# First attention, heads 1 to 7: the score products regrouped, with rows of the operands moved by DMA inside SBUF

## The chip, the cores and the metric

The kernel runs on 1 core of one Trainium2 chip. The metric is the device time of one launch in microseconds (us). The kernel before takes 2406.16 us, the median of 3 runs (2404.14 to 2409.37).

## What is computed

Two blocks follow each other. The first (`first_block`, two layers) is the one that matters here: RMS norm, an input projection, latent attention with 8 heads over 1024 positions, a Fourier branch, two gated projections and an output projection. The second (`second_block`) has a sparse attention and a state-space branch, and is not touched. The part that the change works on is the product of queries and keys:

```python
    def one_block(q_blk):
        sc = jnp.einsum('bhqd,bhkd->bhqk', q_blk, k).astype(jnp.float32) * scale
        p = jax.nn.softmax(sc, axis=-1)
        return jnp.einsum('bhqk,bhkd->bhqd', p.astype(v.dtype), v)
...
    q = jnp.concatenate([q[..., :QK_NOPE_DIM], _apply_rope(q[..., QK_NOPE_DIM:], cos, sin)], axis=-1)
    k = jnp.concatenate([k[..., :QK_NOPE_DIM], _apply_rope(k[..., QK_NOPE_DIM:], cos, sin)], axis=-1)
```

The head dimension d, over which the product contracts, is 96: 64 without rotation (NOPE) and 32 with it (ROPE).

## The kernel before, in words

**Precision.** TensorE is fed with values in a rounded format (fp32r). To keep more of fp32, an operand x is split into a rounded part ("hi") and the rest ("lo"), and a product becomes three: hi by hi, hi by lo, lo by hi.

**Units.** The attention of a layer runs in 64 units u: head h = u // 8, and 128 queries, block t = u % 8. The scores of a unit are 128 by 1024 fp32 in two neighbouring banks of PSUM (banks 0 and 1 for even u, 2 and 3 for odd u), so each product is issued for two halves n of 512 keys: 6 products of 128 by 512 (`scores`, L732). The operands hold the head dimension on the 128 partitions, 96 rows used and 32 of zeros: `qkT[h % 2]` is (qh, kh), `qkT_lo[h % 2]` is (ql, kl), each 128 by 1024, so heads take turns in two sets of buffers. R3aR holds the hi tiles, WR the lo ones.

**One step u of TensorE** (the loop at the end of the attention): `scores(u + 1)`; if u is even, `pv_pair(u - 1)`, the products of the probabilities of two units with the values (32 products of 64 columns, L756); if u stands in `QK_TURNS`, one `qk_turn` (4 transposes, L564, of one half of q or k of a coming head, into bank 7); then `p_turn(u)`, 8 transposes of the probabilities into banks 4 and 5. DVE takes in its step u the maximum of the scores (`negm`, L2282), then the copies of the transposed probabilities of unit u - 1 (L2290, L2291 or L2295), and, if a turn stood in step u - 1, `qk_rest` (L2265), which computes the lo part and frees bank 7. ACT computes the exponentials (L1591) and, in the step of a turn, the hi part (`qk_copy`, L1561). Every engine has its order written out by hand, and they meet in semaphores: `free[b]` counts the releases of bank b, `full[b]` its fillings.

**Turns.** Head h is turned in four turns i: the two halves of q, then the two of k. For h from 2 on they stand in steps 8(h-1) - 1, + 1, + 3 and + 5; for head 1 in steps 1, 2, 3 and 5; head 0 is turned before the loop. Bank 7 is one bank, so a turn waits until the `qk_rest` of the turn before has released it.

**SP**, the queue that issues nearly all DMAs, loads the weights of the coming stages (`chunk`). In the attention it issues nothing: it waits for `s_o`, the end of the attention, before chunk 5.

Of the kernel before, what the change touches and what calls it, by code (L numbers as in the profile page):

```python
# [10 lines left out]
F32 = mybir.dt.float32  # L11
# [89 lines left out]
def qk_steps(h):  # L101
    return [1, 2, 3, 5] if h == 1 else [NT * (h - 1) + n for n in (-1, 1, 3, 5)]
# [11 lines left out]
IDX_EVICT = [(2, 0, 6), (2, 1, 7), (0, 0, 2), (1, 0, 4), (0, 1, 3), (1, 1, 5)]  # L114


def turn_bank(h, i):
    return 4 + i if h == 0 else 7
# [50 lines left out]
def build(nc, a, out):  # L169

    with ExitStack() as ctx:
        def sb(name, shape, dt=F32):
            return ctx.enter_context(nc.sbuf_tensor(name, shape, dt))
# [7 lines left out]
        def sem(name):  # L181
            return ctx.enter_context(nc.semaphore(name))
# [15 lines left out]
        u_mid = sb("u_mid", [P, FG, P])  # L198
# [51 lines left out]
        qkT_lo = [[qk_lo[:, i, :], qk_lo[:, 2 + i, :]] for i in range(2)]  # L250
        oT = R2a
# [34 lines left out]
        def flat(t):  # L286
            return t[:, :, :].rearrange("p a b -> p (a b)")
# [41 lines left out]
        CT = flat(u_mid).rearrange("p (i q c) -> p i q c", i=2, q=NPAIR)  # L329
# [93 lines left out]
        s_qkT = sem("qkT_rounded")  # L423
        s_nm = sem("neg_max_ready")
# [127 lines left out]
        def _(pe):  # L552
# [46 lines left out]
            for l in range(L):  # L599
# [119 lines left out]
                def scores(u):  # L719
                    h, t = u // NT, u % NT  # L720
                    b = 2 * (u % 2)
                    if u < 2:
                        pe.wait_ge(free[b + 1], bk.count(b + 1))
                    begin(b)
                    if t == 0:
                        for i in range(4):
                            if h == 0 or i == 3:
                                pe.wait_ge(free[4 + i], bk.count(4 + i))
                    (qh, kh), (ql, kl) = qkT[h % 2], qkT_lo[h % 2]
                    for n in range(2):  # L730
                        for i, (x, y) in enumerate(((qh, kh), (qh, kl), (ql, kh))):
                            mm = pe.matmul(PS[:, b + n, :], x[:, t * P:(t + 1) * P],  # L732
                                           y[:, n * 512:(n + 1) * 512], start=(i == 0), stop=(i == 2))
                    mm.then_inc(full[b], 1)
# [517 lines left out]
        def _(sp):  # L1252
# [63 lines left out]

            sp.wait_ge(s_init, 3)
            parameters(0)
            for l in range(L):
# [11 lines left out]
                for i in range(2, 5):  # L1331
                    chunk(l, i)
                sp.wait_ge(s_o, l + 1)
# [1715 lines left out]
```

## Time and profile before

The profiled execution took 2408.83 us; the span from its first to its last instruction is 2407.0 us, so 1.8 us lie outside.

| what | value |
|---|---|
| median of the runs | 2406.16 us |
| profiled execution, its span | 2408.83 us, 2407.0 us |
| TensorE busy (PE) | 2334.2 us, 97% |
| weight loads of TensorE (PEld) | 1777.2 us, 74% |
| VectorE (DVE) busy | 1314.7 us, 55% |
| ScalarE (ACT) busy | 943.4 us, 39% |
| GpSimd (POOL) busy | 409.5 us, 17% |
| first attention, layer 0 and layer 1 | about 188 to 405 us and 1019 to 1236 us |
| TensorE clock granted, mean | 0.99 |

Spans of matmuls in the profile overlap, since they are pipelined: what a product costs is the distance from its start to the start of the next one, not its printed duration. A line of a timeline gathers instructions of one line of code that follow each other (x4 is four of them); its first number is the start of the first.

### The profile page before, as it was taken

The numbers are of one execution on the slowest core, as the hardware profiler recorded it, in microseconds if no ns is written. First come the engines' busy times: TensorE is split into PE (matmuls) and PEld (weight loads), VectorE is DVE, ScalarE is ACT, GpSimd is POOL, SyncE is SP. The second block draws the span as 40 slices with busy tenths as digits, with TensorE's granted clock in tenths as the row PEclk, the third lists the DMA queues.
The fourth block names the chain that finished last, engine by engine and source line by source line (L and its number), as shares of the span: only waits on it lengthen the run. The fifth ranks groups of instructions, "written<-read, shape, count | busy, mean of one in ns | idle before, by whom it ended". The sixth has DMA issues, their size and how long they took to land.

```text
span 2407.0 us, 32363 instructions
## 1 busy us (share of the span) xinstructions
PE 2334.2 (97%) x12937; PEld 1777.2 (74%) x12937; DVE 1314.7 (55%) x2232; ACT 943.4 (39%) x1689; POOL 409.5 (17%) x614
## 2 busy tenths in 40 slices
PE   7999999999999999999999999999989999999998
PEld 7887888888777898788878887778755554745554
DVE  5567777242214365577763322336678856447644
ACT  6345556131113243355551311141354548822231
POOL 0034220000000001333100000000148952401011
PEclk9999999999999999999999999999999999999999
DMA  6010001222113210100021222224101011200000
GB/s 220 31 53 1 1 1 37 63 53 53 37 43 140 72 71 31 53 1 2 1 71 27 53 53 53 62 105 150 36 1 45 1 45 45 101 22 27 27 18 35
DMA packets 106645, 116.92 MB, mean 49 GB/s; under 512 B 20832, under 2 KB 78912, under 8 KB 106496
## 3 DMA queue, kind: packets, MB, share of 16 engines
q1 hardware_dynamic: 106208, 113.81, 15.2%
q8 instruction: 103, 1.69, 0.3%
q10 hardware_dynamic: 288, 1.05, 0.1%
q14 instruction: 46, 0.38, 0.1%
HBM read 96.82 MB, written 16.84 MB: 47 GB/s over the span
## 4 chain that ended last, share of the span: by engine, by line
PE 90%; DVE 5%; ACT 2%; issue 1%; POOL 1%; DMA 0%; SPq 0%; DVEq 0%; ACTq 0%
PE PS L732 8%; PE PS L792 7%; PE PS L795 7%; PE PS L798 7%; PE PS L564 7%; PE PS L756 5%; PE PS L950 5%; PE PS L1204 4%; PE PS L845 2%; PE PS L1173 2%; PE PS L1151 2%; PE PS L838 2%; PE PS L841 2%; PE PS L842 2%; PE PS L617 1%; PE PS L619 1%
## 5 line engine op out<-in xcount | busy, mean ns | idle before, releaser
L795 PE MATMUL PS<-hLo,R2bR 128*128 128x512 f32 x768 | 299.0, 389 | 0.0
L792 PE MATMUL PS<-hHi,R2bR 128*128 128x512 f32 x752 | 293.3, 390 | 0.0
L798 PE MATMUL PS<-hHi,R2bR 128*128 128x512 f32 x752 | 292.7, 389 | 0.0
L2303 DVE TENSOR_TENSOR R2bR<-W,R2bR 128x1024 fp32r<-128x1024 f32 x48 | 57.5, 1222 | 267.3 <-ACT R2bR L1575 267.3
L1642 ACT ACTIVATE R3a<-PS,pT 128x512 f32<-128x512 f32 x64 | 42.3, 688 | 403.6 <-PE PS L798 403.5
L1591 ACT ACTIVATE R2b<-PS,negm 128x1024 f32<-128x1024 f32 x128 | 142.6, 1114 | 62.3 <-DVE negm L2282 62.2
L950 PE MATMUL PS<-hT,W 128*128 128x512 f32 x384 | 166.0, 593 | 0.7 <-ACT R L1742 0.7
L795 PEld LDWEIGHTS PS<-hLo,R2bR 128*128 128x128 f32 x768 | 144.3, 188 | 29.5
L2282 DVE TENSOR_REDUCE negm<-PS 128x1 f32<-128x1024 f32 x128 | 156.5, 1222 | 17.0 <-PE PS L732 16.3
L792 PEld LDWEIGHTS PS<-hHi,R2bR 128*128 128x128 f32 x752 | 141.4, 188 | 30.1 <-issue 0.5
L798 PEld LDWEIGHTS PS<-hHi,R2bR 128*128 128x128 f32 x752 | 141.3, 188 | 29.6
L950 PEld LDWEIGHTS PS<-hT,W 128*128 128x128 f32 x384 | 72.5, 190 | 90.9 <-issue 90.8
L756 PEld LDWEIGHTS PS<-R2b,R 128*64 128x64 f32 x2048 | 111.4, 137 | 24.7 <-issue 20.0
L2763 POOL TENSOR_TENSOR R3a<-R3b 128x1024 f32<-128x1024 f32 x2 | 4.8, 2404 | 733.4 <-DVE R3b L2197 733.4
L756 PE MATMUL PS<-R2b,R 128*64 128x128 f32 x2048 | 126.9, 277 | 2.3 <-ACT R2b L1584 2.3
L564 PE MATMUL PS<-identR,R2bR 128*128 128x128 f32 x1100 | 120.4, 252 | 2.6 <-DVE R2b L2290 1.8
L564 PEld LDWEIGHTS PS<-identR,R2bR 128*128 128x128 f32 x1100 | 103.0, 141 | 17.7 <-issue 11.5
L732 PE MATMUL PS<-R3aR 128*128 128x512 f32 x256 | 111.2, 434 | 3.8 <-DVE WR L2265 3.8
L2818 POOL TENSOR_TENSOR R3b<-rt,kpe 128x448 f32<-128x448 f32 x8 | 8.5, 1059 | 558.7 <-ACT u_mid L1715 558.5
L732 PE MATMUL PS<-R3aR,WR 128*128 128x512 f32 x256 | 102.3, 399 | 0.0
L732 PE MATMUL PS<-WR,R3aR 128*128 128x512 f32 x256 | 101.9, 398 | 0.0
L1204 PE MATMUL PS<-W,R 128*128 128x512 f32 x224 | 100.8, 593 | 0.0
(495 smaller groups left out, 5314.3 us busy)
## 6 DMA issues: line engine op xcount, KB each, us to landing
W<-in_w_in SPq DMA_DIRECT2D x10, 2048.0 KB, 8.3
W<-in_w_in SPq DMA_DIRECT2D x33, 512.0 KB, 4.3
W<-in_w_out SPq DMA_DIRECT2D x6, 2048.0 KB, 7.8
xres<-R SPq DMA_DIRECT2D x2, 4096.0 KB, 15.3
R<-xres SPq DMA_DIRECT2D x2, 4096.0 KB, 18.4
W<-in_w_in SPq DMA_DIRECT2D x4, 1024.0 KB, 6.5
R3a<-rsums SPq DMA_DIRECT2D x16, 256.0 KB, 5.5
W<-in_w_attn_proj SPq DMA_DIRECT2D x16, 256.0 KB, 5.8
```

The costliest lines, as they stand in the source:

```text
L564: return pe.transpose(o.bitcast(F32R), x, identR[:, :])
L732: mm = pe.matmul(PS[:, b + n, :], x[:, t * P:(t + 1) * P], y[:, n * 512:(n + 1) * 512], start=(i == 0), stop=(i == 2))
L756: mm = pe.matmul(PS[e * VD:(e + 1) * VD, 6, at_], v_tok[:, k, h, :], PT[e][:, k * P:(k + 1) * P], start=(k == 0), stop=(k == 7))
L792: mm = pe.matmul(o, wHi[c % 2][:, k, :], hi, start=(k == 0), stop=False)
L795: mm = pe.matmul(o, wHi[c % 2][:, k, :], hLo[:, k, ns], start=False, stop=False)
L798: mm = pe.matmul(o, wLo[c % 2][:, k, :], hi, start=False, stop=(k == 7))
L838: mm = pe.matmul(o, wh, yHi[j][:, ns], start=(k == 0), stop=False)
L950: mm = pe.matmul(o, wz[:, k, m * P:(m + 1) * P], xT[:, k, n * 512:(n + 1) * 512], start=(k == 0), stop=(k == 7))
L1204: mm = pe.matmul(o, mix[:, k, t * P:(t + 1) * P], wo[:, k, :], start=(k == 0), stop=(k == 7))
L1591: act.activation(Pb[u % 2], PS[:, b:b + 2, :].rearrange("p a c -> p (a c)"), ACT.Exp, bias=negm[:, u:u + 1], accum_out=rsum[:, u:u + 1]).t ...
L2282: dve.tensor_reduce(negm[:, u:u + 1], PS[:, b:b + 2, :].rearrange("p a c -> p (a c)"), AX.X, ALU.max, negate=True).then_inc(s_nm, 1)
L2303: dve.tensor_tensor(wLo[c % 2], w, wHi[c % 2].bitcast(F32), ALU.subtract).then_inc(s_wlo, 1)
```

## The change

From head 1 on the lo and hi rows are packed so that two products over 128 rows and one over 32 rows compute what three did. With q and k split into NOPE (64 rows) and ROPE (32 rows):

- product 1: q rows are NOPE hi, ROPE hi, ROPE lo; k rows are NOPE hi, ROPE hi, ROPE hi again
- product 2: q rows are NOPE hi, NOPE lo; k rows are NOPE lo, NOPE hi
- product 3, 32 rows: q ROPE hi by k ROPE lo. Its operands stand once for each half n, in rows 64(h%2) + 32n to + 32 of `qC` and `kC`, so that the two halves use different rows of the array.

So the six instructions of a unit stay six: four of 128 rows, two of 32 rows. The rows get to their places by 15 DMAs per head (`move_rows`), issued by SP, all inside SBUF, 32 or 64 rows of 1 to 4 KB each, in an order with waits between them; the first instruction of a head's first unit waits for all 15 (`s_moved`). The turns of k move up: for h from 2 on the four turns stand in steps - 1, + 1, + 2, + 3, for head 1 in steps 1, 2, 3, 4. Head 0 stays as it was. The new tile `kC` shares its memory with `u_mid`.

```diff
 def qk_steps(h):
-    return [1, 2, 3, 5] if h == 1 else [NT * (h - 1) + n for n in (-1, 1, 3, 5)]
+    return [1, 2, 3, 4] if h == 1 else [NT * (h - 1) + n for n in (-1, 1, 2, 3)]
...
+MOVES = 15
+def c_rows(h, n):
+    return slice(64 * (h % 2) + 32 * n, 64 * (h % 2) + 32 * n + 32)
...
-                    for n in range(2):
-                        for i, (x, y) in enumerate(((qh, kh), (qh, kl), (ql, kh))):
-                            mm = pe.matmul(PS[:, b + n, :], x[:, t * P:(t + 1) * P],
-                                           y[:, n * 512:(n + 1) * 512], start=(i == 0), stop=(i == 2))
+                    if h == 0:
...
+                    else:
+                        if t == 0:
+                            pe.wait_ge(s_moved, 16 * MOVES * (l * (H - 1) + h))
+                        for i, (x, y) in enumerate(((qh, kh), (ql, kl))):
+                            for n in range(2):
+                                pe.matmul(PS[:, b + n, :], x[:, ts_], y[:, n * 512:(n + 1) * 512],
+                                          start=(i == 0), stop=False)
+                        q_rope = qC[max(0, t // 2 - 1)]
+                        at_ = slice(t % 4 * P, (t % 4 + 1) * P) if t < 4 else slice(t % 2 * P, (t % 2 + 1) * P)
+                        for n in range(2):
+                            r = c_rows(h, n)
+                            mm = pe.matmul(PS[:, b + n, :], q_rope[r, at_], kC[r, :], start=False, stop=True)
                     mm.then_inc(full[b], 1)
...
+            def move_rows(l, h):
+                (qh, kh), (ql, kl) = qkT[h % 2], qkT_lo[h % 2]
+                moved = MOVES * (l * (H - 1) + h - 1)
+                bk.take(7)
+                bk.take(7)
+                sp.wait_ge(free[7], bk.count(7))
+                move(qh[QK:P, :], ql[NOPE:QK, :]).then_inc(s_moved, 16)
+                for n in range(2):
+                    r = c_rows(h, n)
+                    move(qC[0][r, :], qh[NOPE:QK, 0:512]).then_inc(s_moved, 16)
+                    move(qC[1][r, :], qh[NOPE:QK, 512:768]).then_inc(s_moved, 16)
+                    move(qC[2][r, :], qh[NOPE:QK, 768:1024]).then_inc(s_moved, 16)
+                sp.wait_ge(s_moved, 16 * (moved + 7))
+                move(ql[NOPE:P, :], ql[0:NOPE, :]).then_inc(s_moved, 16)
+                sp.wait_ge(s_moved, 16 * (moved + 8))
+                move(ql[0:NOPE, :], qh[0:NOPE, :]).then_inc(s_moved, 16)
+                for n in range(2):
+                    ns = slice(512 * n, 512 * n + 512)
+                    bk.take(7)
+                    sp.wait_ge(free[7], bk.count(7))
+                    move(kh[QK:P, ns], kh[NOPE:QK, ns]).then_inc(s_moved, 16)
+                    move(kC[c_rows(h, n), :], kl[NOPE:QK, ns]).then_inc(s_moved, 16)
+                    sp.wait_ge(s_moved, 16 * (moved + 11 + 3 * n))
+                    move(kl[NOPE:P, ns], kh[0:NOPE, ns]).then_inc(s_moved, 16)
...
                 for i in range(2, 5):
                     chunk(l, i)
...
+                for h in range(1, H):
+                    move_rows(l, h)
```

How the instructions stand: TensorE, attention of layer 0, before. `identR,uHi` x4 is a turn of q or k, `identR,R2bR` x8 a turn of the probabilities, L756 the products with the values; the six rows of L732 are the scores of a unit.

```order
L564 MATMUL PS<-identR,uHi 128x128 x4
L564 MATMUL PS<-identR,R2bR 128x128 x8
L732 MATMUL PS<-R3aR 128x512
L732 MATMUL PS<-WR,R3aR 128x512
L732 MATMUL PS<-R3aR,WR 128x512
L732 MATMUL PS<-R3aR 128x512
L732 MATMUL PS<-WR,R3aR 128x512
L732 MATMUL PS<-R3aR,WR 128x512
L756 MATMUL PS<-R2b,R 64x128 x16
L564 MATMUL PS<-identR,R2bR 128x128 x8
L732 MATMUL PS<-R3aR 128x512
```

TensorE, after, where the turns of head 2 stand in steps 10 and 11:

```order
L574 MATMUL PS<-identR,uHi 128x128 x4
L574 MATMUL PS<-identR,R2bR 128x128 x8
L751 MATMUL PS<-R3aR 128x512 x2
L751 MATMUL PS<-WR 128x512 x2
L757 MATMUL PS<-k_rope_rest,WR 128x512 x2
L574 MATMUL PS<-identR,uHi 128x128 x4
L574 MATMUL PS<-identR,R2bR 128x128 x8
L751 MATMUL PS<-R3aR 128x512 x2
L751 MATMUL PS<-WR 128x512 x2
L757 MATMUL PS<-k_rope_rest,WR 128x512 x2
L780 MATMUL PS<-R2b,R 64x128 x16
```

The turns now stand in two steps on end, with only the scores of one unit between them, and each unit ends in a pair of 32-row products.

DVE, before, from the `qk_rest` of head 2's second turn on (R2b<-PS are copies of the turned probabilities):

```order
L2265 TENSOR_TENSOR WR<-PS,R3aR 128x512 [waits qkT_rounded,bank_full7]
L2282 TENSOR_REDUCE negm<-PS 128x1 [waits bank_full2]
L2290 COPY R2b<-PS 128x512 [waits bank_full5]
L2291 COPY R2b<-PS 128x512
L2282 TENSOR_REDUCE negm<-PS 128x1 [waits bank_full0]
L2295 COPY R2b<-PS 128x512 [waits bank_full4]
L2265 TENSOR_TENSOR WR<-PS,R3aR 128x512 [waits qkT_rounded,bank_full7]
L2282 TENSOR_REDUCE negm<-PS 128x1 [waits bank_full2]
L2290 COPY R2b<-PS 128x512 [waits bank_full5]
```

DVE, after, from the same instruction on:

```order
L2329 TENSOR_TENSOR WR<-PS,R3aR 128x512 [waits qkT_rounded,bank_full7]
L2346 TENSOR_REDUCE negm<-PS 128x1 [waits bank_full2]
L2354 COPY R2b<-PS 128x512 [waits bank_full5]
L2355 COPY R2b<-PS 128x512
L2329 TENSOR_TENSOR WR<-PS,R3aR 128x512 [waits qkT_rounded,bank_full7]
L2346 TENSOR_REDUCE negm<-PS 128x1 [waits bank_full0]
L2359 COPY R2b<-PS 128x512 [waits bank_full4]
L2329 TENSOR_TENSOR WR<-PS,R3aR 128x512 [waits qkT_rounded,bank_full7]
L2346 TENSOR_REDUCE negm<-PS 128x1 [waits bank_full2]
```

The third `qk_rest` stood behind the second maximum and copy of the next unit; now one stands in each of three steps that follow each other.

SP, after: the moves of one head. Before, SP had no instruction here.

```order
L1344 DMA R3aR<-WR 32x1024 [waits bank_free7]
L1344 DMA rtR<-R3aR 32x512
L1344 DMA WR<-R3aR 32x256 x2
L1344 DMA rtR<-R3aR 32x512
L1344 DMA WR<-R3aR 32x256 x2
L1344 DMA WR<-WR 64x1024 [waits qk_rows_moved]
L1344 DMA WR<-R3aR 64x1024 [waits qk_rows_moved]
L1344 DMA R3aR<-R3aR 32x512 [waits bank_free7]
L1344 DMA k_rope_rest<-WR 32x512
L1344 DMA WR<-R3aR 64x512 [waits qk_rows_moved]
L1344 DMA R3aR<-R3aR 32x512 [waits bank_free7]
```

Behind these stand one more k_rope_rest<-WR 32x512 and WR<-R3aR 64x512, the latter again behind a wait for `qk_rows_moved`.

## Rows read from the trace of the kernel before

**Rows 1.** Page: busy us (share) xinstructions; shares of the chain that ended last.

```profile
PE 2334.2 (97%) x12937; PEld 1777.2 (74%) x12937; DVE 1314.7 (55%) x2232; ACT 943.4 (39%) x1689; POOL 409.5 (17%) x614
...
PE 90%; DVE 5%; ACT 2%; issue 1%; POOL 1%; DMA 0%; SPq 0%; DVEq 0%; ACTq 0%
```

**Rows 2.** Windows, one head: us; busy (count) of PE, PEld, DVE, ACT, POOL; clock; DMA.

```profile
241.30:267.70 26.40, 26.40 (x259) 22.37 (x258) 21.04 (x27) 14.04 (x24) 8.93 (x11) 1.00 0.01 2
```

**Rows 3.** Timeline, two units of head 2, turns of head 3: start us, us, engine, line, operation [idle before].

```profile
250.43 0.46 PE L732 MATMUL PS<-R3aR 128*128 128x512 f32 x1
...
251.64 0.68 DVE L2265 TENSOR_TENSOR WR<-PS,R3aR 128x512 fp32r<-128x512 f32 x1
...
251.97 1.97 PE L756 MATMUL PS<-R2b,R 128*64 128x128 f32 x32
...
254.57 0.47 PE L732 MATMUL PS<-R3aR 128*128 128x512 f32 x1
...
257.00 0.47 PE L732 MATMUL PS<-R3aR 128*128 128x512 f32 x1
```

**Rows 4.** Timeline, PE: last score products of a unit, first of its 64-column products.

```profile
257.99 0.39 PE L732 MATMUL PS<-WR,R3aR 128*128 128x512 f32 x1
...
258.22 0.39 PE L732 MATMUL PS<-R3aR,WR 128*128 128x512 f32 x1
...
258.54 0.55 PE L756 MATMUL PS<-R2b,R 128*64 128x128 f32 x6
```

**Rows 5.** Timeline, PE, second block: 32-row products, four to a row of the view.

```profile
1741.53 0.51 PE L1036 MATMUL PS<-R2bR,uHi 32*128 32x512 f32 x4
...
1741.87 0.40 PE L1036 MATMUL PS<-hLo,uHi 32*128 32x512 f32 x4
...
1742.11 0.40 PE L1036 MATMUL PS<-R2bR,uHi 32*128 32x512 f32 x4
...
1742.43 0.82 PE L1047 MATMUL PS<-W,hT 128*128 128x512 f32 x1
```

**Rows 6.** Timeline, head 1's turns, and the first score products of heads 1, 3.

```profile
200.81 0.47 PE L732 MATMUL PS<-R3aR 128*128 128x512 f32 x1
...
202.22 0.68 DVE L2265 TENSOR_TENSOR WR<-PS,R3aR 128x512 fp32r<-128x512 f32 x1
...
203.04 0.51 PE L564 MATMUL PS<-identR,uHi 128*128 128x128 f32 x4 [0.62 <-DVE WR L2265]
...
208.24 0.46 PE L732 MATMUL PS<-R3aR 128*128 128x512 f32 x1
...
214.85 0.46 PE L732 MATMUL PS<-R3aR 128*128 128x512 f32 x1
...
267.72 0.47 PE L732 MATMUL PS<-R3aR 128*128 128x512 f32 x1
```

**Rows 7.** Source L1399, copies inside SBUF: ns of an issue, us to landing; DMA issues.

```profile
L1399 SPq DMA_DIRECT2D R3a<-R x32: 559/600/1153, 1836.2 to 1939.0; - x32
...
DMA to landing us min/median/max: 1.8/2.2/2.8
...
R3a<-R SPq DMA_DIRECT2D x4, 64.0 KB, 2.3
```

**Rows 8.** Timeline, SP, and source L1340: loads of 64 rows of 4 KB.

```profile
420.91 4.96 SPq L1340 DMA_DIRECT2D R3a<-rsums  x8
...
DMA to landing us min/median/max: 3.8/5.5/7.3
```

**Rows 9.** Timeline and windows: idle times of PE, and the granted clock behind.

```profile
187.93 0.54 PE L732 MATMUL PS<-R3aR 128*128 128x512 f32 x1 [1.88 <-DVE WR L2265]
...
188.20:191.60 3.40, 3.40 (x9) 2.65 (x8) 0.96 (x1) 0.00 (x0) 3.16 (x8) 0.50 0.00 0
...
1755.06 0.51 PE L1036 MATMUL PS<-R2bR,uHi 32*128 32x512 f32 x4 [2.04 <-ACT R3a L1768]
...
1757.00:1761.00 4.00, 3.81 (x20) 2.25 (x18) 3.82 (x4) 2.39 (x4) 3.84 (x5) 1.00 0.00 0
```

More of the change, by code:

```diff
@@ L197, in build @@
         dft_d = sb("dft_d", [P, 2 * P])
-        u_mid = sb("u_mid", [P, FG, P])
+        u_mid, kC = sb2("u_mid", "k_rope_rest", [P, FG * P])
+        u_mid = u_mid[:, :].rearrange("p (g c) -> p g c", g=FG)
         with nc.sbuf_tensor("signs", [P, S], mybir.dt.int8) as signs:
@@ L250, in build @@
         qkT_lo = [[qk_lo[:, i, :], qk_lo[:, 2 + i, :]] for i in range(2)]
+        qC = [x.rearrange("p a b c -> p (a b c)") for x in (rtR[:, :, :, :],)] + [WR[:, i, 4096:4352] for i in range(2)]
         oT = R2a
@@ L328, in build @@
         scr = r3b[:, 1088:1088 + 40 * NPAIR].rearrange("p (i q) -> p i q", i=40)
-        CT = flat(u_mid).rearrange("p (i q c) -> p i q c", i=2, q=NPAIR)
+        CT = u_mid.rearrange("p g c -> p (g c)").rearrange("p (i q c) -> p i q c", i=2, q=NPAIR)
         Bb = rt[:, :, :, :].rearrange("p a b c -> p (a b c)").rearrange("p (i q c) -> p i q c", i=2, q=NPAIR)
@@ L423, in build @@
         s_qkT = sem("qkT_rounded")
+        s_moved = sem("qk_rows_moved")
         s_nm = sem("neg_max_ready")
@@ L729, in scores @@
                     (qh, kh), (ql, kl) = qkT[h % 2], qkT_lo[h % 2]
-                    for n in range(2):
-                        for i, (x, y) in enumerate(((qh, kh), (qh, kl), (ql, kh))):
-                            mm = pe.matmul(PS[:, b + n, :], x[:, t * P:(t + 1) * P],
-                                           y[:, n * 512:(n + 1) * 512], start=(i == 0), stop=(i == 2))
+                    ts_ = slice(t * P, (t + 1) * P)
+                    if h == 0:
+                        for n in range(2):
+                            for i, (x, y) in enumerate(((qh, kh), (qh, kl), (ql, kh))):
+                                mm = pe.matmul(PS[:, b + n, :], x[:, ts_],
+                                               y[:, n * 512:(n + 1) * 512], start=(i == 0), stop=(i == 2))
+                    else:
[10 more added lines that the diff above has]
+                            mm = pe.matmul(PS[:, b + n, :], q_rope[r, at_], kC[r, :], start=False, stop=True)
                     mm.then_inc(full[b], 1)
@@ L1315, in chunk, with move @@
                     load(k512, a["w_out"][l, :, n0:n0 + 512].rearrange("(k p) c -> p k c", p=P))
+            bk = Banks(full, free)
+            def move(dst, src):
+                return sp.dma_start(dst.bitcast(F32), src.bitcast(F32))
+            def move_rows(l, h):
[14 more added lines that the diff above has]
+                move(ql[0:NOPE, :], qh[0:NOPE, :]).then_inc(s_moved, 16)
+                for n in range(2):
+                    ns = slice(512 * n, 512 * n + 512)
[5 more added lines that the diff above has]
+                    move(kl[NOPE:P, ns], kh[0:NOPE, ns]).then_inc(s_moved, 16)
             sp.wait_ge(s_init, 3)
@@ L1332, in _ @@
                     chunk(l, i)
+                for n in ROUND[:7]:
+                    bk.skip(n)
+                bk.take(turn_bank(0, 3))
+                for h in range(1, H):
+                    move_rows(l, h)
+                for b, n in enumerate(FIXED):
+                    bk.n[b] += n - (4 * (H - 1) + 1 if b == 7 else 0)
+                for n in ROUND[7:]:
+                    bk.skip(n)
                 sp.wait_ge(s_o, l + 1)
```

## The prediction, made before the changed kernel ran

> **What bounds the kernel now.** I read the busy shares and the chain of waits first: TensorE is busy 97% of the span and holds 90% of the chain that ended last; DVE holds 5% [rows 1]. Then the window of one head of the first attention, the only place that the change touches: in 26.4 us PE is busy all 26.4, DVE 21.0, ACT 14.0, POOL 8.9, and the DMA engines stand at 1% [rows 2]. So inside the attention time is what PE spends from start to start. Then the timeline: two units take 257.00 - 250.43 = 6.57 us, one of about 4.1 with the products with the values in it and one of about 2.4 [rows 3]. One score product follows the other in 0.23 us (257.99 to 258.22) [rows 4], so six make 1.4 us of a unit. DVE's 21.0 of 26.4 us leave room on average, but not everywhere, as head 1's turns show below.
>
> **The change: products.** There are 56 units in a layer from head 1 on, 112 in both. Each loses two products of 128 rows, 2 x 0.23 = 0.46 us, and gets a pair of 32 rows. The nearest rows are the 32-row products of the second block [rows 5]: four start together, so products in different rows of the array do run beside each other, and the pair should cost one slot. But the slots there are 0.34 (1741.53 to 1741.87, first), 0.24 (second) and 0.32 us (1742.11 to 1742.43, last, until full-height products go on), against 0.23: a change of the array's shape costs about 0.1 us behind the change, since the weights are then loaded in the open, and about 0.1 us at the way out. The way in costs the same: the last score product before the 64-column products keeps 258.54 - 258.22 = 0.32 us [rows 4]. A single pair is first and last at once. Where full-height transposes follow (every second unit), it costs 0.09 in + 0.34 + 0.09 out = 0.52, 0.06 more than the 0.46 removed. Where the 64-column products follow, their way in is paid already: 0.43, 0.03 less. The sum is 56 x 0.06 - 56 x 0.03 = +2 us. Bounds: if nothing is lost at the changes of shape, -112 x 0.23 = -26 us; if the pair doesn't run together, +26 more, +28 us. I take +2, since each of its terms has a row.
>
> The Trainium skill, page "TensorEngine Tiling (Array Packing)", section "Key Properties", says that tiles work independently and that a change of the tiling mode drains the engine. By the first sentence alone this edit would give 26 us; by the second it gives nothing. The rows above bear out both, with 0.1 us for each edge.
>
> **The change: turns.** For heads 2 to 7 turns now stand in three steps on end. Before, head 1 does so in steps 1, 2, 3, and its row shows what follows: the turn of step 3 starts at 203.04 after 0.62 us in which PE waits for DVE's L2265, which must release bank 7 and is queued behind two copies [rows 6]. The two units around it (200.81 to 208.24) take 7.43 us [rows 6] against 6.57 [rows 3]: 0.8 us per head. Head 1's last turn goes from step 5 to step 4, behind the products with the values, where bank 7 has long been released: nothing. POOL, at 8.9 of 26.4 us [rows 2], sees its turns earlier and has room.
>
> **The change: moves.** 15 DMAs per head stand in five waves, each waiting for the one before: seven moves; one of 256 KB; one of 256 KB with two of 64 KB; one of 128 KB with two of 64 KB; one of 128 KB. SP had no DMA there (1% [rows 2]), so no load is delayed, and the next one on its queue waits for the end of the attention anyway. But the head's first scores wait for all 15. The 32 copies of up to 64 KB inside SBUF take 0.60 us to issue, and land 1.8 to 2.8, median 2.2 us, after the start of the issue, those of 64 KB in 2.3 [rows 7]; eight loads in a row are issued in 4.96 us, 0.62 each, and the first of these 256-KB loads lands 3.8 us after its issue [rows 8]. So:
>
> - seven moves: 6 x 0.62 + 2.2 = 5.9 us
> - 256 KB: no row has it inside SBUF; between 2.3 for 64 KB and 3.8, I take the middle, 3.0
> - 256 KB + two: the last is issued 2 x 0.62 later, + 2.2 = 3.4
> - 128 KB + two: again 3.4
> - 128 KB: 2.6, between the same ends but nearer the copies
> - four wakings of SP and one of PE, at about 0.05: 0.2
>
> Together 18.5 us. Bounds: all at 0.60 and 1.8, 3.6 + 5 x 1.8 + 2 x 1.2 = 15.0 us; all at 0.62 and 3.8, 3.7 + 5 x 3.8 + 2 x 1.24 = 25.2 us.
>
> The Trainium skill, page "DMA: Bandwidth & Descriptors", section "Anatomy of one DMA — SWDGE (gpsimd) path", puts a fixed cost of about 2 us on every DMA, and the page "SBUF — State Buffer", "Door 1: The DMA port swizzle", has 64 partitions reach half of the ports; an estimate from both for a move of 256 KB is 2.0 + 1.2 = 3.2 us. The rows of this case agree with the first (1.8 to 2.8), and the sum would be 0.3 us longer.
>
> What the chain has to fit into: it starts when DVE has released the second turn of q and ends at the head's first scores. For head 3 these are 251.64 + 0.68 = 252.32 [rows 3] and 267.72 [rows 6], 15.4 us; all heads from 2 on have the same in the trace. For head 1 the second turn stands in step 2: 202.22 + 0.68 = 202.90 and 214.85 [rows 6], 11.9 us. The 0.8 us of the turns lie inside the window, so they don't count a second time where the chain is the later. Heads 2 to 7: 18.5 - 15.4 = 3.1 us late, 12 x 3.1 = 37 us in two layers. Head 1: 18.5 - 11.9 = 6.6 us, 13 us in two layers. PE has nothing to do meanwhile: the turns and transposes of its step are queued behind the waiting scores, and with them ACT's and DVE's work.
>
> **The clock.** PE then stands idle for 3.1 - 0.8 = 2.3 us per head, 6.6 at head 1. An idle time of 1.88 us has 3.4 us at half clock (0.50) behind it, one of 2.04 us stays at 1.00 [rows 9]. 3.4 us at half clock lose 1.7 us of PE's work. I take half of the 12 waits and both of head 1: 8 x 1.7 = 14 us.
>
> **Sum.** 2 + 37 + 13 + 14 = +66 us on the profiled execution's 2408.8 us, 2475 us. That execution lies 2.7 us above the median of 2406.2, which gives 2472 us.
>
> **Rivals.**
>
> A. The forecast, the chain of moves is late at every head. For it: five landings on end are near 2 us each in any row, and seven issues cost 4 us. Between chains of 16.5 and 22 us it is 2440 to 2530 us. Chance 0.70.
>
> B. The chain fits for heads 2 to 7, that is, it stays under 15.4 + 0.8 = 16.2 us. Then the turns cost 12 x 0.8 = 10 us, head 1 waits about 2 x 3.1 = 6, with 3 for the clock, and the products add 2: 21 us, 2427 us. For it: the quickest copies land in 1.8 us. Against it: those of 64 KB take 2.3 [rows 7], and the chain has moves of 128 and 256 KB. Chance 0.13.
>
> C. The chain is as slow as the upper rows, beyond 22 us: at 25.2 us heads 2 to 7 are 9.8 us late and head 1 13.3, which gives 118 + 27 us, with 24 for the clock 171 us, 2577 us. For it: the 256-KB loads of [rows 8]; against it: they read DRAM, and eight are in flight. Chance 0.10.
>
> D. Faster. A pair costs one slot and the changes of shape are hidden in this queue, -26 us, and the chain fits everywhere but head 1 (6 us); with the turns' 10 us the sum is -10 us, 2396 us. It decides at a chain of 16.2 us and a pair under 0.35 us. Against it: [rows 4] and [rows 5] show an edge at every change of shape. Chance 0.04.
>
> E. Nothing to be measured: as B, but with half of the gain of D and a chain under 13 us, 2401 to 2411 us. Chance 0.03.
>
> **The numbers.** The likeliest is A, 2472 us. 8 in 10 are held from 2424 (B inside) to 2545 us (A, and the lower half of C). About 0.2%, 5 us, is what a measurement of this kernel can tell from no change: faster 0.04, same 0.03, slower 0.93.
>
> **What would show it.** Right: in the profile after, PE's first scores of each head have a wait of 2 to 3 us, at head 1 of 6 to 7 us, put down to a DMA; SP's moves of a head span about 18 us, seven issues of 0.6 us first; two units without a wait still take 6.5 to 6.6 us; the last turn but one of each head waits about 0.6 us for DVE's `qk_rest`; stretches at half clock stand behind some of the waits; outside the attention nothing moves. Wrong: no wait at the first scores of heads 2 to 7 (the moves land sooner than the rows say), or two units in clearly under 6.4 us (the changes of shape cost less), or waits above 6 us at every head (moves of 64 rows are slow).

## The result, and the profile after

| | before | after |
|---|---|---|
| median of the runs, us | 2405.52 (2404.14 to 2409.37) | 2463.89 (2460.92 to 2466.49) |
| profiled execution: span, us | 2407.0 | 2460.8 |
| mean granted clock of TensorE | 0.990 | 0.988 |

The ratio is 1.0236, with a 95% interval of 1.022 to 1.0251: the changed kernel is slower by 58 us. The prediction was 2472 us, between 2424 and 2545.

The page of the kernel after, with the rows that answer to [rows 1], and the group of the score products over all 128 rows (columns: line, engine, operation, shapes, count, busy us, mean ns, idle time before them and what ended it):

```profile
PE 2344.3 (95%) x12937; PEld 1753.2 (71%) x12937; DVE 1312.9 (53%) x2232; ACT 940.4 (38%) x1689; POOL 409.4 (17%) x614
...
PE 77%; DVE 8%; DMA 7%; SPq 4%; issue 2%; ACT 2%; POOL 1%; DVEq 0%; ACTq 0%
...
L751 PE MATMUL PS<-R3aR 128*128 128x512 f32 x224 | 81.1, 444 | 31.6 <-DMA WR<-R3aR 31.6
```

TensorE does nothing less than before: it is busy for 10 us more. But DMA and its queue, at 0% of the chain before, now hold 11% of it, and the first score product of a head waited 31.6 us in all for a DMA. The table of waits, stretch of layer 0's attention, gives two waits of PE that matter (columns: who waited for what, total us, times, longest):

```profile
PE PS L751 <- DMA WR<-R3aR: 18.4, 7, 6.6
...
PE PS L574 <- DVE WR L2329: 4.5, 7, 0.7
```

One of each stands at every head from 1 to 7. The chain of moves of one head (head 5 of layer 0), from the timelines of DVE, SP and PE (start, duration, engine, line, operation, idle time before it):

```profile
330.23 0.68 DVE L2329 TENSOR_TENSOR WR<-PS,R3aR 128x512 fp32r<-128x512 f32 x1
...
330.94 0.51 SPq L1344 DMA_DIRECT2D R3aR<-WR  x1
...
336.51 0.50 SPq L1344 DMA_DIRECT2D WR<-WR  x1
339.36 0.49 SPq L1344 DMA_DIRECT2D WR<-R3aR  x1
...
342.87 0.50 SPq L1344 DMA_DIRECT2D WR<-R3aR  x1
...
346.48 0.50 SPq L1344 DMA_DIRECT2D WR<-R3aR  x1
...
348.81 0.47 PE L751 MATMUL PS<-R3aR 128*128 128x512 f32 x1 [1.34 <-DMA WR<-R3aR]
```

The second turn of q is released at 330.23 + 0.68 = 330.91, the scores start at 348.81: a window of 17.9 us, where it was 15.4 before. The five waves take 5.6, 2.9, 3.5, 3.6 and 2.3 us. Over the 12 heads from 2 to 7 of both layers the window is 17.5 to 19.9 us, mean 18.2; at head 1 it is 18.9 and 18.7, where it was 11.9. Layer 0 has the longer ones: four of its issues took 1.3 to 1.8 us, and two of layer 1's 1.4 and 1.5.

The line of the moves, as a whole (the second row is us from the start of an issue to its landing, answering to [rows 7]):

```profile
L1344 SPq DMA_DIRECT2D WR<-R3aR x98: 487/590/1472, 203.2 to 1258.2; - x98
...
DMA to landing us min/median/max: 1.8/2.2/3.6
```

The last turn but one, which now stands behind `qk_rest` of the turn before it (it answers to 203.04 in [rows 6]):

```profile
334.61 0.50 PE L757 MATMUL PS<-k_rope_rest,WR 32*128 32x512 f32 x2
335.76 0.52 PE L574 MATMUL PS<-identR,uHi 128*128 128x128 f32 x4 [0.65 <-DVE WR L2329]
```

Two units with the products in their new form, PE's timeline (it answers to [rows 3, 4]):

```profile
340.93 0.70 PE L751 MATMUL PS<-R3aR 128*128 128x512 f32 x2
341.47 0.63 PE L751 MATMUL PS<-WR 128*128 128x512 f32 x2
342.03 0.50 PE L757 MATMUL PS<-k_rope_rest,WR 32*128 32x512 f32 x2
342.46 0.89 PE L574 MATMUL PS<-identR,R2bR 128*128 128x128 f32 x8
343.18 0.70 PE L751 MATMUL PS<-R3aR 128*128 128x512 f32 x2
...
344.27 0.50 PE L757 MATMUL PS<-k_rope_rest,WR 32*128 32x512 f32 x2
344.70 1.97 PE L780 MATMUL PS<-R2b,R 128*64 128x128 f32 x32
```

The pair of 32 rows keeps PE for 0.43 us, whichever product follows.

And the clock, in windows (us from the start; length; busy and count of PE, PEld, DVE, ACT, POOL; granted clock; DMA share and GB/s). The first row begins inside the wait of 6.56 us at head 1 and reaches 6.4 us beyond it, the second lies behind the wait of 2.60 us at head 2, the third behind one of 1.83 us at head 6; the last two are whole heads, from first scores to first scores, answering to [rows 2]:

```profile
217.00:227.20 10.20, 6.43 (x24) 4.33 (x24) 2.47 (x3) 2.29 (x4) 0.00 (x0) 0.50 0.11 26
...
254.60:261.40 6.80, 6.80 (x36) 4.73 (x36) 3.80 (x5) 2.39 (x5) 0.00 (x0) 0.50 0.00 0
...
378.30:389.50 11.20, 11.16 (x94) 8.24 (x96) 8.74 (x13) 5.75 (x10) 0.00 (x0) 1.00 0.01 1
...
1173.50:1202.20 28.70, 27.02 (x257) 20.67 (x257) 20.97 (x28) 13.87 (x24) 8.90 (x11) 1.00 0.22 51
253.70:287.50 33.80, 29.88 (x256) 22.53 (x256) 20.99 (x27) 13.88 (x24) 8.89 (x11) 0.90 0.19 44
```

Only four heads have such a stretch at 0.50, which is 1.2 GHz: heads 1, 2 and 3 of layer 0 and head 1 of layer 1. The bookkeeping of the attention, from its first score product to the end of its last product with the values: it is 57.4 us longer in both layers (217.5 to 250.6 and 216.9 to 241.2), the rest of the span 3.6 us shorter. Late scores make 12 x (18.2 - 15.4) = 34 us, and 18.9 + 18.7 - 2 x 11.9 = 14 us at head 1. Outside the window, from the scores to the release of the second turn, a head takes 11.15 to 11.2 us at full clock, against 11.0 to 11.1 before (1.5 us in all), and 13.8 to 14.0 with a stretch at 0.50, 2.7 us more: 11 us at four heads. That is 60 us, 3 more than there is to explain. 2.4 of them come back at the start: from the first score product of a layer to the release of head 1's second turn the kernel before took 15.0 and 15.3 us, with a stretch at 0.50 in each layer, and the changed kernel 13.9 us in both, with none. In layer 0 TensorE had waited 1.88 us there before [rows 9] and 1.89 us now:

```profile
187.94 0.47 PE L744 MATMUL PS<-R3aR 128*128 128x512 f32 x1 [1.89 <-DVE WR L2329]
...
188.20:191.60 3.40, 2.74 (x12) 1.89 (x11) 1.85 (x2) 0.73 (x1) 3.23 (x7) 1.00 0.00 0
```

### The profile page after: what moved, and what is told of

Same layout as the page of the kernel before. It is cut to its first block, busy times and chain, and to the rows that moved or that the text cites. A ratio compares the mean times of both kernels' runs of the same rounds, so it can differ in the third digit from the quotient of the medians.

```text
span 2460.8 us, 32573 instructions
## 1 busy us (share of the span) xinstructions
PE 2344.3 (95%) x12937; PEld 1753.2 (71%) x12937; DVE 1312.9 (53%) x2232; ACT 940.4 (38%) x1689; POOL 409.4 (17%) x614
## 3 DMA queue, kind: packets, MB, share of 16 engines
q1 hardware_dynamic: 118080, 134.01, 18.2%
## 4 chain that ended last, share of the span: by engine, by line
PE 77%; DVE 8%; DMA 7%; SPq 4%; issue 2%; ACT 2%; POOL 1%; DVEq 0%; ACTq 0%
PE PS L816 7%; PE PS L819 7%; PE PS L822 7%; PE PS L974 4%; PE PS L1228 4%; SPq L1344 3%; PE PS L574 3%; DMA k_rope_rest<-WR 3%; PE PS L869 2%; DMA WR<-R3aR 2%; PE PS L1197 2%; PE PS L1175 2%; PE PS L751 2%; PE PS L780 2%; PE PS L862 2%
## 5 line engine op out<-in xcount | busy, mean ns | idle before, releaser
L780 PEld LDWEIGHTS PS<-R2b,R 128*64 128x64 f32 x2048 | 113.5, 140 | 19.1 <-issue 11.2
L574 PEld LDWEIGHTS PS<-identR,R2bR 128*128 128x128 f32 x1100 | 103.6, 142 | 20.6 <-issue 13.3
L751 PE MATMUL PS<-R3aR 128*128 128x512 f32 x224 | 81.1, 444 | 31.6 <-DMA WR<-R3aR 31.6
L1625 ACT ACTIVATE R3aR<-PS 128x512 fp32r<-128x512 f32 x64 | 37.9, 598 | 144.9 <-PE PS L574 144.9
L2745 DVE COPY hT<-PS 128x512 f32<-128x512 f32 (+3 forms) x64 | 37.7, 589 | 94.4 <-PE PS L574 94.4
## 6 DMA issues: line engine op xcount, KB each, us to landing
R<-xres SPq DMA_DIRECT2D x2, 4096.0 KB, 18.2
```

What stands on the lines that cost most here:

```text
L574: return pe.transpose(o.bitcast(F32R), x, identR[:, :])
L751: pe.matmul(PS[:, b + n, :], x[:, ts_], y[:, n * 512:(n + 1) * 512], start=(i == 0), stop=False)
L780: mm = pe.matmul(PS[e * VD:(e + 1) * VD, 6, at_], v_tok[:, k, h, :], PT[e][:, k * P:(k + 1) * P], start=(k == 0), stop=(k == 7))
```

## The experiments

**One part alone: the turns.** The kernel before, with the new steps of the turns and nothing else. The theory: this costs one wait of 0.8 us per head. The rival: DVE has room, nothing happens.

```
 def qk_steps(h):
-    return [1, 2, 3, 5] if h == 1 else [NT * (h - 1) + n for n in (-1, 1, 3, 5)]
+    return [1, 2, 3, 4] if h == 1 else [NT * (h - 1) + n for n in (-1, 1, 2, 3)]
```

> The kernel before with the new steps of the turns and nothing else. My theory: bank 7 is one bank, and the turn of the third step on end waits about 0.6 us for DVE's qk_rest at each of heads 2 to 7, 0.8 us with what follows, 12 heads in two layers: +10 us on the kernel before, 2415 us. The rival, that DVE's 20% of free time takes the turns up: within 2 us of the kernel before.

Measured: 2419.06 us, ratio 1.0056 (1.0039 to 1.0073), 12.5 us over the kernel before on the same chip, where 10 were expected. PE's timeline of this kernel, first the wait, then a unit of the old form for comparison with the one above:

```profile
258.85 0.51 PE L564 MATMUL PS<-identR,uHi 128*128 128x128 f32 x4 [0.61 <-DVE WR L2265]
...
264.06 0.46 PE L732 MATMUL PS<-R3aR 128*128 128x512 f32 x1
...
265.51 0.81 PE L564 MATMUL PS<-identR,R2bR 128*128 128x128 f32 x8
266.16 0.47 PE L732 MATMUL PS<-R3aR 128*128 128x512 f32 x1
```

The window from the second turn's release to the scores is 16.3 us at heads 2 to 6, 16.9 at head 7, 12.2 at head 1. So the turns cost 0.9 us per head, near what the theory has, 1.4 to 1.5 at head 7 and some 0.25 at head 1, where the prediction had nothing.

**One part alone: the products.** The changed kernel without the moves, without the wait for them and with the old steps. The products over 128 rows read what lies in the tiles, and those of 32 rows read rows of `qh` and `kl`: the regrouping of the rows is left out, so the scores are other numbers, and only the time is of use. The same holds for the kernel behind it.

```
-                            mm = pe.matmul(PS[:, b + n, :], q_rope[r, at_], kC[r, :], start=False, stop=True)
+                            mm = pe.matmul(PS[:, b + n, :], qh[r, ts_], kl[r, n * 512:(n + 1) * 512], start=False, stop=True)
...
-                for h in range(1, H):
-                    move_rows(l, h)
```

> The changed kernel without its moves, without the wait for them, and with the old steps of the turns; the 32-row products read rows of qh and kl where they lie, so the scores of heads 1 to 7 are not the reference's. What is left is the change of the products. My theory: a pair of 32-row products costs one slot and about 0.1 us at each edge, +0.1 us where transposes follow (56 units) and -0.03 us where 64-column products follow (56 units): +4 us on the kernel before, 2410 us, no wait at the first scores of a head. Rival one, no cost at the edges: -26 us, 2380 us. Rival two, the change costs by its products and not by its moves: most of the 58 us stay, 2450 us or more.

Measured: 2412.29 us, ratio 1.0017 (1.0006 to 1.0028), 5.7 us slower; 4 were expected. No gain, and by the median a little more loss than the 2 us of the prediction, though the interval, 1.4 to 6.7 us, doesn't exclude these. The trace gives the larger number: a head from 2 on takes 26.86 us where it took 26.48 before, which makes 14 x 0.38 = 5.3 us. Its timeline has the same pair as the changed kernel's:

```profile
256.47 0.50 PE L755 MATMUL PS<-WR,R3aR 32*128 32x512 f32 x2
256.90 0.54 PE L574 MATMUL PS<-identR,uHi 128*128 128x128 f32 x4
```

**The pair in one place of the array.** As before, but both products of 32 rows use the same 32 rows, so that they can't run beside each other. If the pair in different rows did already run one after the other, nothing changes.

```
-                            r = c_rows(h, n)
+                            r = c_rows(h, 0)
```

> As e2_products_alone, but both halves of the 32-row product use the same 32 rows of the array. The scores of heads 1 to 7 are again not the reference's. If the pair in e2 runs beside each other since its rows differ, the second product here costs a slot of its own, 0.23 us in 112 units: +26 us over e2. If rows don't matter (the pair ran one behind the other, or both run together here too): same as e2.

Measured: 2437.05 us, ratio 1.0125 (1.011 to 1.014), 24.8 us over the kernel above; 112 x 0.23 = 26 was expected. In its timeline the pair keeps PE for 0.66 us instead of 0.43:

```profile
251.86 0.73 PE L755 MATMUL PS<-WR,R3aR 32*128 32x512 f32 x2
252.52 0.54 PE L574 MATMUL PS<-identR,uHi 128*128 128x128 f32 x4
```

So the pair does run side by side and saves one slot of 0.23 us; all of it is used up by the changes of shape around it.

**A shorter chain.** All parts of the change, but of the 15 moves only four are waited for one behind another; the other 11 are issued under a semaphore of their own, beside them. If the chain is what makes the scores late, the wait goes, and what is left is the sum of the two parts above.

```
-MOVES = 15
+CHAIN, SIDE = 4, 11
...
+                landed = chain(qh[QK:P, :], ql[NOPE:QK, :], 1)
+                for c in copies[:2]:
+                    side(*c)
+                landed()
+                landed = chain(ql[NOPE:P, :], ql[0:NOPE, :], 2)
+                for c in copies[2:5]:
+                    side(*c)
+                landed()
+                move(ql[0:NOPE, :], qh[0:NOPE, :]).then_inc(s_side, 16)
...
+                    landed = chain(kC[r[n], :], kl[NOPE:QK, ns], 3 + n)
+                    side(kh[QK:P, ns], kh[NOPE:QK, ns])
```

> The changed kernel with the same 15 moves, but only four of them waited for one behind another; the six copies to qC and the others are issued while those are on their way, under a semaphore of their own. By the durations of the changed kernel's trace the chain is 2.2 + 2.9 + 0.6 + 2.3 + 0.6 + 2.3 + 2.3 = about 13 us instead of 18. My theory, the head's first scores wait for the chain: no wait at heads 2 to 7 (they have 15.4 us and more), 1 to 2 us at head 1, no half clock behind; what is left is the turns (+10) and the products (+4): about 2422 us. The rival, that DMA traffic inside SBUF or the number of moves costs the time: 2464 us as the changed kernel.

Measured: 2429.65 us, ratio 1.0092 (1.0074 to 1.0111). The waits for a DMA in layer 0's attention:

```profile
PE PS L753 <- DMA WR<-R3aR: 1.2, 1, 1.2
```

That is head 1's; from head 2 on there is none, and the window is 16.3 to 16.4 us at heads 2 to 6, that of the turns alone. At head 4 (release at 282.44 + 0.68 = 283.12, scores at 299.49):

```profile
282.44 0.68 DVE L2343 TENSOR_TENSOR WR<-PS,R3aR 128x512 fp32r<-128x512 f32 x1
...
299.49 0.46 PE L753 MATMUL PS<-R3aR 128*128 128x512 f32 x1
```

The parts add up: 12.5 for the turns and 5.7 for the products, 1.2 and 2.1 for the waits of both head 1s, and 1.4 for one stretch of 3.4 us at 0.50 behind the second (12.55 us from the scores to the second turn instead of 11.2), make 22.9; measured were 23.1. The 2422 us expected were 8 too low, mostly because turns and products were put at 14 us and cost 18. So 34 of the 58 us of the changed kernel come from the length of the chain, the half clock behind its waits included.

**The old turns under the full chain.** The changed kernel with the old steps of the turns. By the prediction's working the 0.8 us of the turns lie inside the window, so that taking them away gives nothing.

```
-    return [1, 2, 3, 4] if h == 1 else [NT * (h - 1) + n for n in (-1, 1, 2, 3)]
+    return [1, 2, 3, 5] if h == 1 else [NT * (h - 1) + n for n in (-1, 1, 3, 5)]
```

> The changed kernel with the old steps of the turns, so that the moves and the products are alone. My theory: the 0.8 us of the turns lie inside the time in which TensorE would wait for the chain anyway, so that taking them out gains nothing: the last turn of k is released 13 us after the second of q, and two more moves of 2.3 us with their issues end the chain at about 18.2 us, as in the changed kernel (17.8 to 18.6). 2460 to 2470 us. The rival, that costs add up: 2464 - 12.5 = 2451 us. Another, that the turns had to move up for the chain: clearly above 2470 us.

Measured: 2491.06 us, ratio 1.0349 (1.0314 to 1.0383), 27 us **over** the changed kernel. Only the second rival, that the turns had to move up for the chain, allows such a time. The trace shows a little of it: the last turn is now released 13.0 us after the second of q instead of 7.0, and at four of the twelve heads from 2 on a move waits for it. At head 6 of layer 0 the move is issued at 382.83, when it could have gone some 0.5 us earlier:

```profile
382.13 0.68 DVE L2329 TENSOR_TENSOR WR<-PS,R3aR 128x512 fp32r<-128x512 f32 x1
...
382.83 0.51 SPq L1344 DMA_DIRECT2D R3aR<-R3aR  x1
```

That is 2 us in all. The windows of the twelve heads are 17.9 to 19.4 us, mean 18.7 against 18.2, which makes 6 of the 27 us. The rest is elsewhere: the wait at the end of the window is longer by the stall that it now lacks, and the clock follows. The four executions differ as their mean granted clocks do: 2481 and 2486 us at 0.981 and 0.979, 2496 and 2499 us at 0.971 and 0.972, the last being the one profiled. PE's timeline and windows at head 4 of layer 0 (the windows: the stretch at half clock, which begins inside the wait, and the head from there to the next):

```profile
323.23 1.19 PE L751 MATMUL PS<-R3aR 128*128 128x512 f32 x2 [3.56 <-DMA WR<-R3aR]
...
321.50:331.70 10.20, 8.47 (x38) 5.94 (x40) 3.80 (x5) 2.45 (x5) 0.00 (x0) 0.50 0.06 13
...
323.20:356.00 32.80, 30.64 (x257) 23.14 (x257) 21.07 (x27) 13.99 (x24) 8.91 (x11) 0.86 0.19 45
```

The head takes 32.8 us at a mean clock of 0.86, against 28.7 at 1.00 in the changed kernel. Eleven of the 14 heads here have a stretch of 6.8 or 10.2 us at 0.50, one has 3.4 us, two none.

**One wave more.** The changed kernel with a 16th move, a repeat of the last, waited for like the others.

```
-MOVES = 15
+MOVES = 16
...
+                sp.wait_ge(s_moved, 16 * (moved + 15))
+                move(kl[NOPE:P, ns], kh[0:NOPE, ns]).then_inc(s_moved, 16)
```

> The changed kernel with a sixteenth move per head, a repeat of the last one, waited for in its turn. If the chain sets when a head's scores start, each of 14 heads starts one landing later, 2.2 to 2.4 us: +31 to +34 us, and up to 10 us more for stretches at half clock: 2495 to 2508 us. If the scores wait for something else, or a wait has slack left: under +10 us.

Measured: 2525.07 us, ratio 1.0492 (1.0476 to 1.0507), 61 us over the changed kernel where 31 to 44 were expected. The windows grow as expected, to 19.7 to 20.6 us at most heads, some 2.1 us each. They and head 1's make 31 us of the 61. Every head here has a stretch at half clock, and from the scores to the second turn the twelve heads with a next one take 21 us more than in the changed kernel. Head 4 of layer 0, timeline and window:

```profile
330.77 1.20 PE L751 MATMUL PS<-R3aR 128*128 128x512 f32 x2 [3.31 <-DMA WR<-R3aR]
...
330.40:337.20 6.80, 6.43 (x24) 4.34 (x24) 2.48 (x3) 2.29 (x4) 0.00 (x0) 0.50 0.00 0
```

Two misses in the same direction, then, with the same suspect, the clock. The waits and the stretches occur together, which doesn't show yet that the one costs what the other is blamed for.

**The clock taken away.** The theory: half clock behind the wait makes the old turns 27 us slower than the changed kernel. The rival: the old steps hold up the units or the chain, and the clock is incidental. To tell them apart PE is given work while it waits: products whose result the first score product overwrites, put ahead of the wait. The chain of DMAs isn't touched. The same fill goes into the changed kernel.

```
                         if t == 0:
+                            for _ in range(26 if h == 1 else 8):
+                                pe.matmul(PS[:, b, :], v_tok[:, 0, 0:2, :], v_tok[:, 0, :, :], start=True, stop=True)
                             pe.wait_ge(s_moved, 16 * MOVES * (l * (H - 1) + h))
```

> The changed kernel with the old turn steps, and TensorE's wait for the moved rows filled: ahead of it come products whose result the first score product overwrites, 8 at heads 2 to 7 (8 x 0.23 us, a full product's slot, = 1.8 us of the 2.1 to 3.5 us that this wait lasts unfilled) and 26 at head 1 (6.0 us of 6.6). They stand where TensorE only waits, so they should neither delay nor hasten the chain of DMAs. Theory (the half clock behind these waits is what makes the version with the old turn steps 27 us slower than the changed kernel, 2491 against 2464): no half clock behind the first scores, the windows stay 18 to 19.5 us, and the time falls to 2445 to 2460, under the changed kernel's own. Rival (the old turns make the chain itself or the units slower, the clock is incidental): 2485 to 2500, with the windows as before.

> The changed kernel with its wait for the moved rows filled in the same way, 4 products at heads 2 to 7 (0.9 us of the 1.0 to 3.3 us) and 26 at head 1 (6.0 us of 6.6). Theory: the four stretches of half clock (10.2, 6.8 and 6.8 us in layer 0, 10.2 in layer 1), which made the work up to the second turn 2.7 us longer at four heads, shrink or go: 2464 - 11 = 2453, between 2450 and 2458. Rival (the half clock costs nothing here, because the work behind it waits for other engines anyway): 2464.

Measured: 2539.06 us (ratio 1.0548, 1.0532 to 1.0564) and 2507.93 us (1.0419, 1.0401 to 1.0436), both far too slow, and neither theory is tested: the fill was longer than the wait. `v_tok` has another type than the score products' operands, and of the second kernel's four fill products the timeline shows eight instructions, 0.4 us apart:

```profile
295.99 3.67 PE L749 MATMUL PS<-R 128*128 128x512 f32 x8
299.10 1.03 PE L753 MATMUL PS<-R3aR 128*128 128x512 f32 x2
```

Four products kept PE for 3.1 us where 0.9 was meant. With operands of the score products' own type (the previous head's q and k tiles):

```
+                                pe.matmul(PS[:, b, :], qkT[(h - 1) % 2][0][:, 0:P], qkT[(h - 1) % 2][1][:, 0:512], start=True, stop=True)
```

> As the run before with the old turn steps and a filled wait, but the fill is sized from the right operand type: there a fill product of plain float32 ran as two instructions of 0.4 us (28 to 26 us at head 1, 6.5 at the others), here the operands are the previous head's q and k tiles, the type of the score products, 0.23 us each: 8 at heads 2 to 7 = 1.8 us, 26 at head 1 = 6.0 us. Theory (the half clock behind the wait is what makes the old turn steps 27 us slower than the changed kernel): 2445 to 2460. Rival (the chain or the units themselves are slower with the old steps): 2485 to 2500.

> The changed kernel with 4 fill products at heads 2 to 7 (0.9 us of the 1.0 to 3.3 us of its wait) and 26 at head 1 (6.0 us of 6.6), of the score products' type. Theory: the four stretches of half clock shrink or go: 2464 - 11 = 2453, between 2450 and 2458. Rival (the half clock costs nothing here): 2464.

Measured: 2461.63 us for the old turns (1.0222, 1.0202 to 1.0243) and 2455.33 us for the changed kernel (1.0204, 1.0187 to 1.022). The fill, work that computes nothing, makes the first **29 us faster** and the second 8.6 us faster. The first lies 2 us above the range expected, the second inside its own (2450 to 2458); the rivals' 2485 to 2500 and 2464 are out. Head 3 of layer 0 with the old turns, timeline and window of the whole head before it:

```profile
277.50 2.08 PE L749 MATMUL PS<-R3aR 128*128 128x512 f32 x8
279.68 0.73 PE L753 MATMUL PS<-R3aR 128*128 128x512 f32 x2
...
250.70:279.70 29.00, 28.90 (x265) 21.95 (x265) 21.03 (x27) 14.00 (x24) 8.92 (x11) 1.00 0.22 51
```

The head takes 29.0 us at clock 1.00 where it took some 33 with the wait unfilled; the windows are still 17.9 to 20.0 us, mean 18.8, so neither the chain nor the old turns have become quicker: the 29 us are the clock's. In the profiled execution four heads keep a wait of 1.35 to 2.27 us with a stretch of 6.8 us at 0.50 behind it; that one is the slowest of the four, 2474 us against 2457 to 2464, and whether such stretches also hold the median above the range isn't shown. In the changed kernel with its fill the same row of head 4:

```profile
307.62 1.16 PE L749 MATMUL PS<-R3aR 128*128 128x512 f32 x4
308.93 0.73 PE L753 MATMUL PS<-R3aR 128*128 128x512 f32 x2
```

There the four stretches of half clock at the first scores have shrunk to one of 6.8 us. So the 8.6 us are about what the clock costs the changed kernel, to within one such stretch.

**The short chain with its turns spread out.** The kernel with the short chain, and the turns of heads 2 to 7 in steps -1, 1, 3, 4 instead of -1, 1, 2, 3, which takes the stall of 0.8 us away where the chain has room.

```
-    return [1, 2, 3, 4] if h == 1 else [NT * (h - 1) + n for n in (-1, 1, 2, 3)]
+    return [1, 2, 3, 4] if h == 1 else [NT * (h - 1) + n for n in (-1, 1, 3, 4)]
```

> e4_short_chain with the turns of heads 2 to 7 in steps -1, 1, 3 and 4. The turn of step 4 stands behind the products with the values, when bank 7 has been released, so the 0.8 us of the turns go at 12 heads (-10 us), while the last turn is now released about 4.5 us ahead of the head's scores and two moves on end take about 4.6: 0 to 0.5 us late per head. About 2419 us to e4's 2430. If the turns' wait wasn't what e4 still paid: 2430 us.

Measured: 2426.93 us, ratio 1.008 (1.0064 to 1.0097), 2.7 us less than with the short chain, not the 10.6 expected, and too little to tell from no change. Heads 2 to 6 have windows of 15.8 to 16.2 us (head 2 of layer 0 16.6), most of them 0.4 to 0.6 shorter. Head 7 has lost 1.9 us in each layer. The timeline there shows ACT with a long copy ahead of the exponentials, and PE waiting for these:

```profile
375.24 1.99 ACT L1643 ACTIVATE uHi<-hT 128x1024 fp32r<-128x1024 f32 x2
...
378.38 0.91 PE L575 MATMUL PS<-identR,R2bR 128*128 128x128 f32 x8 [1.57 <-ACT R2b L1669]
```

The turn now falls into the step with that copy, and 3.4 us at 0.50 stand behind the wait (379.1 to 382.5; in layer 1 likewise). That the copy is the cause is read from the timeline; no run moves it away. No version here beats the kernel before, and none with its products in this order would: the products alone, with no move at all, are 5.7 us slower than the six of before.

## Why the prediction held, and where it didn't

**Products: the mechanism right, the size off.** The two products of a pair run side by side, as forecast, and the pair costs 0.43 us where the 64-column products follow, as forecast. The way in is 342.03 - 341.47 = 0.56 for two products instead of 2 x 0.23, 0.10 us, as forecast. The step that was mis-sized is the way out to the transposes. The prediction put 0.52 us on the pair there, both edges in it, 0.06 over the 0.46 removed. Measured are 342.46 - 340.93 = 1.53 us from the first score product to the transposes, against 265.51 - 264.06 = 1.45 in the old form, which is the 0.08 over that it should be. But then the eight transposes take 343.18 - 342.46 = 0.72 us, against 266.16 - 265.51 = 0.65: together 0.15 us. A part of the edge is paid by the instructions behind the pair. This holds for three of the four such units of a head; the fourth took 2.54 us before and grew by 0.05 only. With -0.03 at the other units a head loses 3 x 0.15 + 0.05 - 4 x 0.03 = 0.38 us, 5.3 us at 14 heads, where the prediction had 2. Two units with no turn's wait take 2.59 + 4.13 = 6.7 us, not 6.5 to 6.6. In the changed kernel most of this lies inside a window that the chain sets, and only some 1.5 us show.

The Trainium skill, page "TensorEngine Tiling (Array Packing)", section "Key Properties", says that a change of the tiling mode drains the engine. The trace agrees, with 0.10 us on the way in, a pair that costs 0.43 us instead of one slot of 0.23, and 0.07 us behind it; one slot saved doesn't pay for that.

**Turns: right, but for their worth.** 0.8 us per head was forecast, the turns alone cost 0.9 with the wait named (0.61 to 0.65 us for DVE's `qk_rest`), 1.4 to 1.5 at head 7, and under the long chain they lie inside the window. What the prediction didn't see is that they are worth something there: they cut the idle time at its end by 0.8 us, and without them the kernel is 27 us slower.

**Moves: right, with shorter waits.** Forecast 18.5 us, measured 18.2 as a mean of 12 heads and 18.8 at head 1. Its terms were 5.9, 3.0, 3.4, 3.4, 2.6 and 0.2 us, the waves of the head shown above 5.6, 2.9, 3.5, 3.6 and 2.3. The move of 256 KB, which no row had inside SBUF and for which the middle between 2.3 and 3.8 was taken, landed so that the next was issued 2.9 us after it; the prediction's estimate from the Trainium skill, 3.2 us, was a little long (it would have added 0.2 us to the sum, not 0.3). Late scores were forecast at 37 + 13 us, measured at 34 + 14. The short chain shows that the waits are the cause: without them 34 us are gone, though its windows keep the 0.9 us of the turns. One sign came only at two heads of twelve: the forecast had PE idle for 3.1 - 0.8 = 2.3 us, the signs had waits of 2 to 3 us, and measured were 1.0 to 3.3, mean 1.6, ten of them under 2. The scores are 2.8 us late, and not 0.8 but 1.2 us of that is filled, with the turns' 0.9 and the products' 0.3.

**The clock: near in its sum, wrong in how it comes about.** Forecast were half of the 12 waits and both of head 1, 1.7 us each, 14 us. Measured were two of the 12 and both of head 1, but with stretches of 6.8 and 10.2 us, not 3.4, and 2.7 us lost at each: 11 us by the trace, 8.6 by the filled wait. Too many times too small a price. The price came from one row of 3.4 us behind 1.88 us of idle time [rows 9], and no row had an idle time of over 2.04 us. That the two errors met in the sum was luck. The expectation for one wave more, with up to 10 us for the clock, and that for the old turns, with nothing for it, missed by some 17 and 21 us.

**Which rival.** A came true, at 2464 us for 2472. B was out by the windows; the kernel with the short chain is nearly its case, 2430 us where B had 2427, but with other terms: 12.5, 5.7, 3.3 and 1.4 us for the turns, the products, head 1 and the clock, where B had 10, 2, 6 and 3. Of D the first half is true (the pair runs side by side), the second is not: the edges aren't hidden.

## What to carry to other kernels

Where work is saved by moving data beside the computation, write down the chain of issues and landings as a sum, and compare it with the window between the data's release and its first use: here 15 small copies in five waves took 18 us for a gain that is at most 0.23 us per unit. Wait only for those moves that must follow each other; four links instead of five waves took the wait away at all heads from 2 on. And when TensorE must wait (the shortest wait here with half clock behind it was 1.35 us), look at the granted clock behind the wait before pricing it, since the wait may cost twice its length: at head 2 a wait of 2.60 us had 2.8 us of slower work behind it.

## What the runs showed of the hardware

**Idle time and clock.** Taken over the changed kernel and six of the experiments, the waits at a head's first scores and the stretches at 0.50 around them: of 11 waits from 0.95 to 1.26 us none had one; of 17 from 1.34 to 2.42 us ten had one; of 27 from 2.60 to 9.11 us all had one, 15 of them of 6.8 us, 11 of 10.2 to 17.1, one of 3.4. In the middle group the length doesn't decide (1.35 us with, 2.42 us without; at the start of layer 0's attention 1.88 us with and 1.89 us without), and what else does stays open. A stretch of 6.8 us at 0.50 cost the head behind it 2.3 to 2.9 us.

**Idle time was cheaper in two pieces.** The changed kernel has a stall of 0.65 us and a wait of 1.0 to 1.8 us at most heads and keeps full clock there; with the old turns there is one wait of 2.1 to 3.6 us and 27 us are lost, some 6 of them in longer windows. Products without a purpose in that wait took 29 us off.

**Small copies inside SBUF.** A move took 0.5 to 0.6 us to issue on SP's queue. From the start of its issue to its landing it took 1.8 to 3.6 us; in layer 0's attention the medians are 1.8 us for 32 KB, 2.0 to 2.5 for 64 KB, 2.2 to 2.3 for 128 KB and 2.8 to 3.0 for 256 KB. Eight times the bytes cost 1.0 to 1.2 us more, so most of a move is its fixed part. The Trainium skill, page "SBUF — State Buffer", section "The DMA setup-cost knee (why "@ 1 MiB" ≠ asymptote)", has a fixed cost of roughly 2 us for every transfer (the section that the prediction names has the same figure for DMAs issued from GpSimd; these are issued by SP), and the rows agree, with 1.8 us for the smallest.
